# A hybrid attention and SwiGLU layer on one core: border and down products rearranged, gate/up products with both column chunks side by side

**Profiler page.** One profiled execution on the slowest core, in us unless ns is written; L12 is line 12 of the kernel. 1 busy time (PEld: TensorE's weight loads), 2 busy tenths in 40 slices (PEclk: granted clock), 3 DMA queues, 4 the chain that ended last, 5 costly groups with the idle time before them and its releaser, 6 DMA issues.

```text
span 1529.3 us, 28714 instructions
## 1 busy us (share of the span) xinstructions
PE 1476.5 (97%) x10202; PEld 1366.5 (89%) x10202; DVE 931.4 (61%) x1505; ACT 705.7 (46%) x1592; POOL 593.6 (39%) x413
## 2 busy tenths in 40 slices
PE   6999999999999999999998899999999999999996
PEld 5899999989899898998687899999999999788674
DVE  6565463674746558745448556555555566657778
ACT  6355355564755647633345333333333333554353
POOL 2201101102010111243133788777888872414441
PEclk9999999999999999999999999999999999999999
DMA  6112112102121221445323133223333325933235
GB/s 200 49 52 65 52 53 72 53 30 69 61 61 51 70 63 46 137 150 185 99 83 111 42 104 103 90 82 95 103 103 103 103 69 181 369 113 85 83 94 206
DMA packets 158368, 150.68 MB, mean 99 GB/s; under 512 B 16488, under 2 KB 127632, under 8 KB 158288
## 3 DMA queue, kind: packets, MB, share of 16 engines
q1 hardware_dynamic: 151376, 140.96, 29.6%
q10 hardware_dynamic: 6912, 8.65, 1.6%
HBM read 107.60 MB, written 41.99 MB: 98 GB/s over the span
## 4 chain that ended last, share of the span: by engine, by line
PE 82%; DVE 8%; ACT 5%; issue 3%; DMA 1%; POOL 0%; SPq 0%; ACTq 0%; DVEq 0%
PE m_yb L2230 14%; PE m_ya L2230 14%; PE b_gm L1044 9%; PE a_gm L510 6%; PE b_gm L1098 4%; PE a_gm L551 4%; PE m_ya L2255 4%; PE o_tb L2255 3%; PE m_ya L2288 3%; PE m_yb L2288 3%; PE m_ya L2297 3%; PE b_ob L1169 2%; PE m_yb L2297 2%; PE m_yb L2255 2%; PE b_tb L1084 2%
## 5 line engine op out<-in xcount | busy, mean ns | idle before, releaser
L902 POOL TENSOR_TENSOR w_lo<-w_raw,w_hi 128x1024 fp32r<-128x1024 f32 x19 | 46.2, 2439 | 278.6 <-ACT w_hi L930 278.6
L2230 PE MATMUL m_ya<-f_xc,w_hi 128*128 128x264 f32 x704 | 142.6, 285 | 6.0 <-DVE f_temps L2513 3.4
L2230 PE MATMUL m_yb<-f_xc,w_hi 128*128 128x264 f32 x704 | 144.0, 286 | 2.4 <-DVE f_temps L2513 2.4
L1911 ACT ACTIVATE w_hi<-w_raw 128x512 fp32r<-128x512 f32 x88 | 55.5, 632 | 196.7 <-POOL w_raw L1807 196.7
L1812 POOL TENSOR_TENSOR w_lo<-w_raw,w_hi 128x512 fp32r<-128x512 f32 x88 | 123.4, 1413 | 37.0 <-ACT w_hi L1911 37.0
L2230 PEld LDWEIGHTS m_ya<-f_xc,w_hi 128*128 128x128 f32 x704 | 115.3, 189 | 6.4 <-POOL w_lo L1812 3.6
L2230 PEld LDWEIGHTS m_yb<-f_xc,w_hi 128*128 128x128 f32 x704 | 115.9, 190 | 2.7 <-DVE f_xc L2393 2.5
L1229 DVE TENSOR_TENSOR_SCAN b_fail<-b_fail 128x128 f32<-128x128 f32 (+8 forms) x72 | 93.2, 1294 | 38.7 <-ACT b_fail L958 38.6
L2255 PE MATMUL m_ya<-x_hi 128*128 128x512 f32 x396 | 108.3, 395 | 1.2 <-DVE x_hi L2587 1.2
L1895 POOL TENSOR_TENSOR x_whole<-f_wd_rest 128x512 f32<-128x512 f32 x43 | 64.7, 1507 | 107.9 <-DVE x_hi L2587 106.5
L329 POOL TENSOR_TENSOR w_lo<-w_raw,w_hi 128x1024 fp32r<-128x1024 f32 x15 | 36.2, 2412 | 180.3 <-ACT w_hi L365 180.3
(11 more groups left out here) (334 smaller groups left out, 4685.6 us busy)
## 6 DMA issues: line engine op xcount, KB each, us to landing
f_raw<-act_scratch SPq DMA_DIRECT2D x77, 256.0 KB, 2.9
w_raw<-in_w_in_dram SPq DMA_DIRECT2D x32, 512.0 KB, 4.0
f_raw<-in_w_gate_up_dram SPq DMA_DIRECT2D x22, 512.0 KB, 5.0
f_raw_odd<-in_w_gate_up_dram SPq DMA_DIRECT2D x22, 512.0 KB, 4.6
act_scratch<-x_whole SPq DMA_DIRECT2D x44, 256.0 KB, 2.9
m_gate<-gate_scratch SPq DMA_DIRECT2D x16, 528.0 KB, 4.4
act_scratch<-x_whole SPq DMA_DIRECT2D x11, 768.0 KB, 3.8
f_wd_rest<-in_w_down_dram SPq DMA_DIRECT2D x7, 1024.0 KB, 8.3
```

Source lines behind the costliest of these rows:

```text
L2230: last = pe.matmul(BANK[m][c][:, 0:CH], w_slot(m, w)[:, k, :], left(m, x, k, c), start=(m < 3 and k == 0 and n == 0), stop=(k == 3 and n = ...
```

**Starting point.**

| what | value |
|---|---|
| median of 3 runs | 1530.02 us (1528.91 to 1531.45) |
| the profiled execution, its own time | 1531.11 us |
| its span in the profile | 1529.3 us |
| TensorE (PE) busy | 1476.5 us, 97% |
| VectorE (DVE) busy | 931.4 us, 61% |
| ScalarE (ACT) busy | 705.7 us, 46% |
| GpSimd (POOL) busy | 593.6 us, 39% |
| chain that ended last | PE 82%, DVE 8%, ACT 5%, issue 3%, DMA 1% |

**Reference program.**

```python
def merge(oa, ob, ga, gb, w_br_a, w_br_b, w_out):
    ya = oa @ w_br_a
    yb = ob @ w_br_b
    return (jax.nn.sigmoid(ga) * ya + jax.nn.sigmoid(gb) * yb) @ w_out

def swiglu(h, w_gate_up, w_down):
    gate, up = jnp.split(h @ w_gate_up, 2, axis=-1)
    return (jax.nn.silu(gate) * up) @ w_down
...
    qa, ka, va, qb, kb, vb, ga, gb = mixer_inputs(rms_norm(xp, norm_mix_pre[l]), w_in[l])
    oa = swa_prompt(qa, ka, va, attn_sink[l], rel_bias)
    ob = sb_prompt(qb, kb, vb)
    mix = merge(oa, ob, ga, gb, w_branch_a[l], w_branch_b[l], w_out[l])
    xp = xp + rms_norm(mix, norm_mix_post[l])
    xp = xp + rms_norm(swiglu(rms_norm(xp, norm_ffn_pre[l]), w_gate_up[l], w_down[l]), norm_ffn_post[l])
```

**Change tried.** At the start, the load of the third token tile is issued before the weights, the small tables come after them, the third tile is normalised earlier, and matmuls of the identity whose results nobody reads are put ahead of the first transposes (30) and behind the third tile's (16). Between output projection and gate/up, the last (sample) tile is turned one product later, in two halves into two banks of which one is new; two rests move from GpSimd to VectorE; VectorE normalises the last tile after the first addition of unit 0; and GpSimd prepares the first weights of unit 1 before all rests are made. In units 1 to 21 the loop over chunks moves from outside the 12 matmuls to inside: each weight block is loaded for chunk 0 and at once again for chunk 1, and the waits of both chunks stand ahead of the first matmul. In the down products the group that has no weight sum moves from third to sixth place, and with it the evictions; the rows of the first four tiles are finished during the sixth group and not during the seventh; the last rows are stored half by half.

```diff
                     if t == 0:
                         sp.dma_start(gain[:, :], norm_mix_pre[0:1, :].to_broadcast([P, D])).then_inc(gain_loaded, 16)
+                    elif t == 2:
+                        load(0, COL_QA)
+                        load(1, COL_QA + 2 * HD)
+                    elif t == 3:
+                        load_kv(0)
+                    elif t == 4:
                         sp.dma_start(onehot_sb[:, :], onehot).then_inc(rel_loaded, 16)
                         sp.dma_start(table_sb[:, :], rel_bias).then_inc(rel_loaded, 16)
                         sp.dma_start(sink[:, :], attn_sink[0:1, :].to_broadcast([P, H_A])).then_inc(sink_loaded, 16)
-                    if t == 1:
-                        load(0, COL_QA)
-                    elif t == 2:
-                        load(1, COL_QA + 2 * HD)
-                    elif t == 3:
-                        load_kv(0)
...
+                measure(2)
                 x_parts(0)
                 hi(0, 0)
-                measure(2)
                 x_parts(1)
+                x_parts(2)
                 hi(0, 1)
-                x_parts(2)
                 measure(3)
...
-                pe.wait_ge(ident_ready, 2)
+                def awake(count):
+
+                    for _ in range(count):
+                        pe.matmul(gm[2][:, 0:P], ident_r[:, :], ident_r[:, :], start=True, stop=True)
+
+                pe.wait_ge(ident_ready, 4)
+                awake(30)
                 turn(0)
                 turn(1)
-                pe.wait_ge(rel_loaded, 32)
-                pe.matmul(rel_ps[0:H_A, 0:REL], table_sb[:, :], onehot_sb[:, :], start=True, stop=True).then_inc(rel_ready, 1)
                 turn(2)
+                awake(16)
...
+                        if g == 0 and (j, c) == (1, 0):
+                            pe.wait_ge(rel_loaded, 32)
+                            pe.matmul(rel_ps[0:H_A, 0:REL], table_sb[:, :], onehot_sb[:, :], start=True, stop=True).then_inc(rel_ready, 1)
...
+                normalise(2)
                 x_parts(0)
-                normalise(2)
                 x_parts(1)
-                dve.wait_ge(rel_ready, 1)
-                dve.tensor_copy(rel_sb[:, :], rel_ps[0:H_A, 0:REL]).then_inc(rel_copied, 1)
                 x_parts(2)
...
+                dve.wait_ge(rel_ready, 1)
+                dve.tensor_copy(rel_sb[:, :], rel_ps[0:H_A, 0:REL]).then_inc(rel_copied, 1)
...
-            FIRST_ORDER = ((0, 0), (0, 1), (1, 0), (2, 0), (3, 0), (4, 0), (1, 1), (3, 1), (6, 0), (2, 1), (5, 0), (4, 1), (5, 1), (6, 1))
+            FIRST_ORDER = ((0, 0), (0, 1), (1, 0), (2, 0), (3, 0), (4, 0), (3, 1), (1, 1), (6, 0), (2, 1), (5, 0), (4, 1), (5, 1), (6, 1))
...
+            def turn_bank(t, half):
+                return bm[1] if t == NBLK and half else tb[half]
+
+            X_AT = ((1, 0), (0, 0), (2, 0), (1, 1), (4, 0), (0, 1), (3, 0), (2, 1), (3, 1), (4, 1))
+            ROUND_AT = ((1, 0), (0, 0), (2, 0), (4, 0), (1, 1), (3, 0), (0, 1), (2, 1), (3, 1), (4, 1))
...
-            PRODUCTS = ((5, ("22",), None), (0, ("12", "22"), ALU.subtract), (6, ("11",), None), (3, ("21", "11"), ALU.subtract),
-                        (4, ("11", "22"), ALU.add), (2, ("21", "22"), ALU.add), (7, ("11", "12"), ALU.add))
-            ACT_EVICTS = (2, 1, 1, 0, 0, 0, 0)
-            DVE_EVICTS = (0, 1, 1, 2, 2, 1, 1)
+            PRODUCTS = ((5, ("22",), None), (0, ("12", "22"), ALU.subtract), (4, ("11", "22"), ALU.add), (3, ("21", "11"), ALU.subtract),
+                        (2, ("21", "22"), ALU.add), (6, ("11",), None), (7, ("11", "12"), ALU.add))
+            ACT_EVICTS = (2, 1, 0, 1, 0, 0, 0)
+            DVE_EVICTS = (0, 1, 2, 1, 1, 2, 1)
...
-            ORDER = (NBLK, 0, 1, 2, 3, 4, 5, 6, 7)
+            ORDER = (0, 1, 2, 3, NBLK, 4, 5, 6, 7)
...
-                    sp.wait_ge(y_ready, 2 * o + 2)
+                    if i == NBLK or i < NRT:
+                        sp.wait_ge(y_ready, 2 * o + 2)
...
+                        sp.wait_ge(y_ready, 2 * o + 1 + half)
...
-                def x_low(n, c):
-                    pool.wait_ge(x_rounded, ROUND_AT.index((n, c)) + 1)
-                    pool.tensor_tensor(xpart(n, 1, c), xsum(n, c), xpart(n, 0, c).bitcast(F32), ALU.subtract).then_inc(s_ready, 1)
-
-                pool.wait_ge(x1_ready, NT)
+                pool.wait_ge(xn_ready, NT)
                 w_add(0, 0, 6)
                 w_low(0, 0, 6)
-                pool.wait_ge(xn_ready, NT)
-                x_low(4, 0)
-                x_low(3, 0)
-                pool.wait_ge(x_rest, 6)
-
-                w_parts(0, 1)
+                pool.wait_ge(x_sum, 2)
+                w_add(0, 1, 0)
+                pool.wait_ge(v_added, 3)
+                w_low(0, 1, 0)
+                pool.wait_ge(x_rest, len(X_AT))
+                w_add(0, 1, 1)
+                w_low(0, 1, 1)
+                w_add(0, 1, 2)
+                for m in range(2, 5):
+                    w_low(0, 1, m)
+                w_add(0, 1, 5)
+                w_add(0, 1, 6)
+                w_low(0, 1, 5)
+                w_low(0, 1, 6)
                 w_parts(1, 0)
...
                 BANK = (bg, bu, bm, bg, bu, bg, bu)
 
-                def product(it, e, m, c):
+                def operands(it, e, m, c):
...
+                def piece(m, c, k, n):
+                    w, x = ((0, 0), (1, 0), (0, 1))[n]
+                    return pe.matmul(BANK[m][c][:, 0:CH], w_slot(m, w)[:, k, :], left(m, x, k, c),
+                                     start=(m < 3 and k == 0 and n == 0), stop=(k == 3 and n == 2), skip_group_check=(m >= 3))
+
+                def product(it, e, m, c):
+                    operands(it, e, m, c)
                     for k in range(4):
-                        for n, (w, x) in enumerate(((0, 0), (1, 0), (0, 1))):
-                            last = pe.matmul(BANK[m][c][:, 0:CH], w_slot(m, w)[:, k, :], left(m, x, k, c),
-                                             start=(m < 3 and k == 0 and n == 0), stop=(k == 3 and n == 2), skip_group_check=(m >= 3))
+                        for n in range(3):
+                            last = piece(m, c, k, n)
                     last.then_inc(g_done, 1)
+
+                def both_chunks(it, e, m):
+                    pe.wait_ge(w_rest, unit(it, e) * NW + (m + 1))
+                    operands(it, e, m, 1)
+                    for k in range(4):
+                        for n in range(3):
+                            for c in range(2):
+                                last = piece(m, c, k, n)
+                                if k == 3 and n == 2:
+                                    last.then_inc(g_done, 1)
 
                 def step(it, e, ms=range(NW)):
                     for m in ms:
-                        for c in range(2):
-                            product(it, e, m, c)
+                        both_chunks(it, e, m)
...
                 turn(NBLK - 1)
-                for m, c in FIRST_ORDER[:5]:
+                for m, c in FIRST_ORDER[:6]:
                     product(0, 0, m, c)
-                turn(NBLK)
-                for m, c in FIRST_ORDER[5:]:
+                pe.wait_ge(xn_ready, NT)
+                pe.wait_ge(mix_normed, NT)
+                turn_half(NBLK, 1)
+                pe.wait_ge(h_lo, 2 * NBLK)
+                pe.wait_ge(h_hi, 2 * NBLK)
+                turn_half(NBLK, 0)
+                for m, c in FIRST_ORDER[6:]:
                     product(0, 0, m, c)
                 step(0, 1)
                 with pe.Fori(1, NIT - 1) as it:
...
                 v_add(0, 0, 0, 1)
-                x_low(2, 0)
+                normed_out(NBLK)
+                plain_low(NBLK - 1)
+                left_spot(NBLK - 1)
+                right_spots(NBLK - 1)
+                x_low(1, 1)
                 plain_low(NBLK)
+                x_low(4, 0)
                 left_spot(NBLK)
-                x_low(1, 1)
                 xs(1)
+                right_spots(NBLK)
+                silu_2(0, 0, 0)
+                x_low(0, 1)
                 v_add(0, 0, 1, 1)
-                right_spots(NBLK)
-                x_low(0, 1)
+                x_low(3, 0)
                 v_add(0, 0, 0, 2)
-                silu_2(0, 0, 0)
                 x_low(2, 1)
                 v_add(0, 0, 1, 2)
                 x_low(3, 1)
                 x_low(4, 1)
                 silu_2(0, 0, 1)
                 dve.wait_ge(x_rest, len(X_AT))
-                dve.wait_ge(s_ready, LOW_AT[3, 0])
                 finish(0, 0)
                 step(0, 1)
...
-                    if p == 4 and 4 <= f < 8:
-                        weigh(f, 0)
-                    if p == 5 and f == 2:
+                    if p == 5 and f in (2, 4, 5, 6):
+                        scale((2, 4, 5, 6).index(f))
+                    if p == 5 and f in (1, 3, 4, 5):
+                        weigh((1, 3, 4, 5).index(f), 0)
+                        add((1, 3, 4, 5).index(f))
+                    if p == 5 and f == 7:
```

(100 more changed lines are left out.)

2 lines of the change are left out of this document (removed).

**Outcome.** The kernel now needs 0.67% less time.

The changed kernel takes 1520.45 us (median of 4 runs, 1519.67 to 1521.09) against 1530.74 us of the kernel before (4 runs): a ratio of 0.9933, with a 95% interval of 0.9916 to 0.9951. The profiled executions have spans of 1518.4 and 1529.3 us, a difference of 10.9 us.

| stretch, from first matmul to first matmul | before, us | after, us | difference |
|---|---|---|---|
| start to merge | 621.09 | 616.74 | -4.35 |
| merge and output projection, to unit 0 | 202.91 | 203.15 | +0.24 |
| gate/up units 0 and 1 | 57.19 | 54.45 | -2.74 |
| gate/up units 2 to 21 | 407.34 | 409.61 | +2.27 |
| down products, to the end | 240.78 | 234.45 | -6.33 |

What follows compares the result with a forecast made beforehand. The prediction took TensorE to set the time nearly everywhere, so gains come only where it stands still: 7 (border) + 4 (start) + 4 (last down group) = 15 us, giving 1515 us, range 1506 to 1526.

Steps and rivals of the forecast that it cites:

- Start: Start of the kernel, TensorE working 7.5 of 20 us: earlier third tile and idle matmuls should give about 4 us.
- Last down group: Last down group: the 4.3 us wait for weight rests should go with the work moved out, about 4 us.
- Border: Border to gate/up, 10.8 us lost: earlier weights and two rests fewer on GpSimd should give back about 7 us.
- The steady loop: Steady gate/up loop, TensorE always busy: same matmuls and weight loads, so no gain; slack of about 0.7 us stays positive.
- The way to end slower: Gate/up loop: alternating banks or shorter slack cost 1 us per unit in 21 units, giving 1536 us; chance of slower 0.09.

**Why the prediction was right, and where it was wrong.**

The prediction said 1515 us from three gains: 4 us at the start, 7 us at the border between output projection and gate/up (the first two of 22 gate/up units, 0 and 1), 4 us in the last of the seven groups of the down products, and nothing from the new chunk order in the steady loop. The measured time is 1520.45 us, inside the range of 1506 to 1526 us; the direction was right, the sum 5 us too large.

The main cause of the measured gain lies at the two ends of the kernel: the third token tile is loaded and normalised earlier at the start, and side work of VectorE leaves the last down group. With the down products alone put back as before, the kernel took 1525.34 us; with the start alone put back, 1526.04 us; the changed kernel takes 1520.45 us. So these two parts bring 4.9 and 5.6 us of its 10.3 us gain, or 4.0 and 4.3 us when each run is measured by its ratio to the kernel before that was timed beside it. The border and the loop, 2.7 us won and 2.3 us lost in the traces, nearly cancel.

- *Start, 4 us forecast.* The merge, the next large stage, begins 4.35 us earlier in the trace (616.74 against 621.09 us), and undoing the start costs 5.6 us (4.3 us by the ratios). The size was right; one of the two reasons was wrong. I counted on the idle matmuls (of the identity) to keep TensorE running; without them the kernel takes 1519.34 us, no slower than with them. The new order of loads and normalising alone is enough: TensorE then reaches the full rate on its transposes, and in the traces with and without identity matmuls the first projection matmuls start at 16.07 and 16.24 us and are 0.16 us apart. With the start as before the first starts at 19.72 us and they are 0.30 us apart, half the rate, until 23.1 us. The Trainium skill, page "TensorE: Matmul & The Clock Gate", Part 1, says that the throttled clock is the default and that activity releases it; the trace agrees in so far as the first matmuls start 0.30 us apart with the old order and 0.16 us apart later on. In Part 4 the same page says that a transpose does not count as busy for the clock in the same way, and that the full clock does not engage for it; here, without the identity matmuls, TensorE had run nothing but transposes before its first projection matmul at 16.24 us, and the granted clock was full from 14.37 us on. So for these float32 transposes, which the profile lists as matmuls of the identity, the measurement decides against it.

- *Last down group, 4 us forecast.* The term was sized by the recorded waits of 4.3 us alone, and it came out too small, which hid a part of what the border fell short by. The group fell from 36.3 to 30.65 us, and the tail behind the start of the last matmul from 8.4 to 7.7 us. By the trace VectorE was the limit of that group, busy for 33.8 of 36.3 us; with the finishing of four row tiles moved out it has 28.3 us of work and TensorE has no gap. The sixth group, which took that work, grew only from 30.9 to 31.7 us; it has no weight sums to make. In all, the down products are 5.5 us longer with their part put back; a further 0.8 us of the 6.3 us that the traces differ by, in their first group, is not the work of that part. The new group order and the stores by halves were put back in the same run, so their shares are not told apart from that of the moved finishing.

- *Border, 7 us forecast.* This is the step that failed. Units 0 and 1 together gave 2.7 us. I took a wait of 3.4 us for a silu (gate times its sigmoid) in unit 1 to go away with earlier weights. It stayed, at 4.0 us, and 3.4 us at half the clock came behind it: unit 0 gained 4.9 us and unit 1 lost 2.2 us. The reason is an order I did not read: in unit 1 ScalarE takes the sigmoids behind the roundings of unit 2's weights, and each of those waits for a sum by GpSimd. And GpSimd was not much earlier: it made the first weight block of unit 1 at 835.6 us, but began the second only once all rests (lo parts of the operands) of unit 0 were made, at 844.7 us, 2.8 us before it had begun in the kernel before (847.5 us), while TensorE began unit 1 9.0 us earlier (848.1 against 857.1 us). With the two sigmoids taken ahead of those roundings the kernel takes 1516.74 us, two waits of 1.1 and 1.0 us stand in place of the 4.0 us, and the clock stays full through units 1 and 2.

- *The steady loop, nothing forecast.* The forecast was that the time from a result to the product that needs it, shorter by one product, still left a slack of about 0.7 us (the product in question starts at 1058.67 us in the trace, not at 1058.9, so it was 0.5 us). No wait came up: the slack was enough. But a matmul became 0.7 ns longer, 20.48 us a unit in place of 20.37 us, 2.3 us in all. With the loop over chunks put back outside, the units take 20.37 us again and the kernel 1517.19 us. Avoiding the same weight block twice in a row, with the chunks still alternating, left 20.48 us. So it is the alternation of bank and moving operand or the joined waits; that the extra time lies inside the products, where there are no waits (121.9 ns from start to start in place of 121.3), speaks for the alternation. Which of bank and operand it is stays open. The forecast took "every matmul and every weight load is kept" to mean "the same time", which the trace before could not show.

- *The way to end slower.* I had named a loss of 1 us a unit in the loop from the alternating banks or the shorter slack. A loss with the alternation is real; it measured a ninth of that.

**What to carry to other kernels.**

A wait goes only if the instruction that is waited for can start earlier. Before counting it as won, follow its engine's queue back through what stands in front of it, here a sigmoid on ScalarE behind roundings that wait for GpSimd. And at the end of a kernel look at the busy share of the engine that feeds TensorE (93% of VectorE in the last group), not only at the recorded waits: moving side work one group earlier gave more than the waits added up to (5.5 us against 4.3 us).

**What the runs showed of the hardware.**

A loop of matmuls with TensorE busy throughout can still change its pace: 20.37 us a unit with 12 matmuls to one bank in a row, 20.48 us when each matmul goes to the other bank and takes the other chunk as its moving operand, the same in units 3 to 20 of every trace of either kind. Loading another weight block each time, in place of the same one twice, left it at 20.48 us.

VectorE's own speed in the border goes with GpSimd's work. Two multiplications of 128 x 264 took 0.78 us in the kernel before, at 858.4 us, while GpSimd stood idle (from 857.0 to 861.2 us), and in the changed kernel, where GpSimd was at work, nearly four times that (VectorE before, VectorE after, GpSimd after):

```profile
858.44 0.78 DVE L2535 TENSOR_TENSOR x_whole<-x_whole,f_temps 128x264 f32<-128x264 f32 x2
```

```profile
851.50 2.98 DVE L2576 TENSOR_TENSOR x_whole<-x_whole,f_temps 128x264 f32<-128x264 f32 x2 [1.08 <-ACT f_temps L1971]
```

```profile
851.44 2.74 POOL L1825 TENSOR_TENSOR w_lo<-f_raw_odd,w_hi 128x512 fp32r<-128x512 f32 x2
```

The Trainium skill, page "SBUF — State Buffer", section "Who interferes with whom", says that a VectorE instruction with both inputs in SBUF and a GpSimd instruction that reads SBUF contend; these rows agree with it, though no run takes GpSimd's work away at this place.
